# Up projections of three SwiGLU FFNs computed two chunks at a time, with Strassen's seven products on the first two k tiles

## The diff under test

It acts on the first FFN of the second layer and the second FFN of both layers. There the chunks 1+2, 3+4, 5+6 and 7+8 are done in pairs, and the products of k tiles 0 and 1, 2 token tiles and 2 chunks (a 2x2 by 2x2 product of blocks, eight block products) are formed by Strassen's seven in Winograd's variant: VectorE makes four sums of weight blocks (`up_weight_sums`) and, once for each FFN, four sums of token blocks (`up_token_sums`), and both are split into hi and lo as the operands are. The partial sums are passed between banks: ScalarE copies product 1 from one bank to another (`m1_seed`) and two intermediate sums to SBUF (`u2_copy`, `u3_copy`), VectorE adds these into banks (`m5_seed`, `u3_add`). The other six k tiles are as before, and the units of a pair hold k tiles 0 and 1 of both chunks, 2 to 5 of one chunk, 6 and 7 of both, 2 to 5 of the other. Product 1 of a pair is issued before the last token tile of the chunk ahead of it.

```diff
+    UP_PAIRS = (1, 3, 5, 7)
+
+    def up_pair_no(l, f, c):
+        return len(UP_PAIRS) * (2 * l + f - 1) + UP_PAIRS.index(c)
+
+    def paired(l, f, c):
+        return (l, f) != (0, 0) and c in UP_PAIRS
+
...
+            def two_chunk_parts(u, src, l, a, c):
+
+                dst = w_raw[:, u % SLOTS, :].rearrange("p (k c g n) -> p k c g n", k=2, c=2, g=2)
+                return [(dst[:, k, :, g, :],
+                         src[l, :, a + k, g * FF + c * HC:g * FF + (c + 2) * HC].rearrange("p (c n) -> p c n", c=2))
+                        for k in range(2) for g in range(2)]
...
                 for c in range(FC):
+                    if paired(l, f, c):
+                        u = base + 2 * c
+                        pieces = two_chunk_parts(u, src_in, l, 0, c)
+                        unit(u, at, pieces[:2])
+                        for dst, src in pieces[2:]:
+                            sp.dma_start(dst, src).then_inc(second_k_landed, 16)
+                        unit(u + 1, at, pair_parts(u + 1, src_in, l, 2, c * HC, c * HC + FF))
+                        pieces = two_chunk_parts(u + 2, src_in, l, 6, c)
+                        unit(u + 2, at, pieces[:2])
+                        for dst, src in pieces[2:]:
+                            sp.dma_start(dst, src).then_inc(last_k_landed, 16)
+                        unit(u + 3, at, pair_parts(u + 3, src_in, l, 2, (c + 1) * HC, (c + 1) * HC + FF))
+                    if (l, f) != (0, 0) and (c in UP_PAIRS or c - 1 in UP_PAIRS):
+                        continue
...
-                if e and e[0] == "singles":
+                if e and e[0] == "singles" or up_singles(at.l, u)[1]:
                     act.copy(w_hi[:, u % SLOTS, 0:GN], w_raw[:, u % SLOTS, 0:GN])
                     act.copy(w_hi[:, u % SLOTS, 2 * GN:n], w_raw[:, u % SLOTS, 2 * GN:n]).then_inc(w_split_hi, 1)
...
+                        if paired(l, f, c):
+                            act.wait_ge(unit_done, at.at(2 * UNITS, 2 * SLOTS + 2 * (base + 2 * c + 2) + 1))
...
                                        scale=rstd[:, V_F2 if f else V_X, t:t + 1]).then_inc(gate_ready, 1)
+                        if t == 0 and paired(l, f, c + 1):
+                            m1_seed(c + 1)
                     if c >= 2:
                         hidden_hi(c - 2)
-                    split_hi(base + 2 * c + 4, at)
+                    if paired(l, f, c + 1):
+                        u2_copy(c + 1)
+                    if not paired(l, f, c) or not paired(l, f, c + 2):
+                        split_hi(base + 2 * c + 4, at)
+                    if paired(l, f, c + 1):
+                        u3_copy(c + 1)
                     if c == FC - 1:
...
                     split_hi(base + 2 * c + 5, at)
+                    if paired(l, f, c + 1) and paired(l, f, c + 3):
+                        split_hi(base + 2 * (c + 3), at)
+                        sums_hi(c + 3)
...
+                def m1_seed(c):
+                    n = up_pair_no(l, f, c)
+                    act.wait_ge(m1_done, n + 1)
+                    act.copy(acc[c % 3][1][:, :], acc[c % 3][0][:, :]).then_inc(m1_seeded, 1)
+
+                def u2_copy(c):
+                    n = up_pair_no(l, f, c)
+                    act.wait_ge(m6_done, n + 1)
+                    act.copy(u2_sum, acc[c % 3][1][:, :]).then_inc(u2_copied, 1)
+
+                def u3_copy(c):
+                    n = up_pair_no(l, f, c)
+                    act.wait_ge(m7_done, n + 1)
+                    act.copy(u3_sum, acc[c % 3][1][:, :]).then_inc(u3_copied, 1)
...
+                def sums_hi(c):
+
+                    at = Layer(l)
+                    act.wait_ge(ut_ready, up_pair_no(l, f, c) + 1)
+                    if c == UP_PAIRS[0]:
+                        act.wait_ge(unit_done, at.at(2 * UNITS, 2 * SLOTS + 2 * (base - 1) + 2))
+                    else:
+                        act.wait_ge(unit_done, at.at(2 * UNITS, 2 * SLOTS + 2 * (base + 2 * (c - 2)) + 2))
+                    act.copy(t_hi, t_raw).then_inc(ut_hi_ready, 1)
+
+                def up_token_hi():
+
+                    act.wait_ge(us_raw_ready, 2 * l + f)
+                    act.copy(us_parts[:, :, 0, :], us_raw.rearrange("p (a s) -> p a s", a=2)).then_inc(us_hi_ready, 1)
+
+                if (l, f) != (0, 0):
+                    up_token_hi()
+                    sums_hi(UP_PAIRS[0])
+                    weights_to(base + 3, Layer(l))
+                    act.wait_ge(rstd_ready, Layer(l).at(6, 7 if f else 2))
...
+                up_c = up_singles(at.l, u)[1]
+                if up_c == UP_PAIRS[0]:
+                    up_weight_sums(u, at)
...
+            def up_weight_sums(u, at):
+
+                w = w_raw[:, u % SLOTS, :].rearrange("p (i j n) -> p i j n", i=2, j=2)
+                s = t_raw.rearrange("p (c n) -> p c n", c=4)
+                dve.wait_ge(w_landed[u % SLOTS], at.at(32 * (UNITS // SLOTS), 32 * (u // SLOTS + 1)))
+                dve.wait_ge(second_k_landed, 32 * (up_pair_no(at.l, *up_singles(at.l, u)) + 1))
+                steps.link(dve.tensor_tensor(s[:, 0:2, :], w[:, :, 1, :], w[:, 0, :, :], ALU.subtract))
+                steps.link(dve.tensor_tensor(s[:, 2, :], w[:, 1, 1, :], s[:, 0, :], ALU.subtract))
+                dve.tensor_tensor(s[:, 3, :], w[:, 1, 0, :], s[:, 2, :], ALU.subtract).then_inc(ut_ready, 1)
+
+            def up_token_sums():
+
+                h = xg[:, :, 0:2 * P].rearrange("p t (k s) -> p t k s", k=2)
+                s = us_raw.rearrange("p (i s) -> p i s", i=4)
+                n = steps.mark(dve.tensor_tensor(s[:, 0, :], h[:, 1, 0, :], h[:, 1, 1, :], ALU.add))
+                dve.tensor_tensor(s[:, 2, :], h[:, 0, 0, :], h[:, 1, 0, :], ALU.subtract)
+                steps.wait(n)
+                steps.link(dve.tensor_tensor(s[:, 1, :], s[:, 0, :], h[:, 0, 0, :], ALU.subtract))
+                dve.tensor_tensor(s[:, 3, :], h[:, 0, 1, :], s[:, 1, :], ALU.subtract).then_inc(us_raw_ready, 1)
...
+                    if paired(l, f, c + 1):
+                        m5_seed(c + 1)
+                    if paired(l, f, c) and paired(l, f, c + 2):
+                        sums_lo(c + 2)
...
+                    if paired(l, f, c + 1):
+                        first_split()
+                        u3_add(c + 1)
+                        if paired(l, f, c + 3):
+                            up_weight_sums(base + 2 * (c + 3), at)
...
+                    if paired(l, f, c + 1) and paired(l, f, c + 3):
+                        split_lo(base + 2 * (c + 3), at)
...
+                def m5_seed(c):
+                    dve.wait_ge(u2_copied, up_pair_no(l, f, c) + 1)
+                    o = acc[(c + 1) % 3]
+                    dve.tensor_tensor(o[0][:, :], o[1][:, :], u2_sum, ALU.add).then_inc(m5_seeded, 1)
+
+                def u3_add(c):
+                    dve.wait_ge(u3_copied, up_pair_no(l, f, c) + 1)
+                    o = acc[(c + 1) % 3]
+                    dve.tensor_tensor(o[1][:, :], o[1][:, :], u3_sum, ALU.add).then_inc(u3_added, 1)
+
+                def sums_lo(c):
+                    dve.wait_ge(ut_hi_ready, up_pair_no(l, f, c) + 1)
+                    dve.tensor_tensor(t_lo, t_raw, t_hi.bitcast(F32), ALU.subtract).then_inc(ut_split, 1)
+
+                def up_token_lo():
+                    dve.wait_ge(us_hi_ready, 2 * l + f)
+                    dve.tensor_tensor(us_parts[:, :, 1, :], us_raw.rearrange("p (a s) -> p a s", a=2),
+                                      us_parts[:, :, 0, :].bitcast(F32), ALU.subtract).then_inc(us_ready, 1)
...
+                if (l, f) != (0, 0):
+                    up_token_lo()
+                    sums_lo(UP_PAIRS[0])
+                    weights_to(base + 3, Layer(l))
...
+                    if g == G_FFN2:
+                        up_token_sums()
                     update(b, 1, 0, u_end + 2, pairs[1], factor, at)
                     weights_to(u_end + 4, at)
...
+                def into(o, s_hi, s_lo, w_h, w_l, first=False, last=False):
+
+                    pe.matmul(o, s_hi, w_h, start=first, stop=False, skip_group_check=True)
+                    pe.matmul(o, s_hi, w_l, start=False, stop=False, skip_group_check=True)
+                    return pe.matmul(o, s_lo, w_h, start=False, stop=last, skip_group_check=True)
+
+                def plain(o, u, at_w, k, t, first=False, last=False):
+
+                    cols = slice(at_w * GN, (at_w + 1) * GN)
+                    rows = slice(t * P, (t + 1) * P)
+                    return into(o, xT_hi[:, k, rows], xT_lo[:, k, rows], w_hi[:, u % SLOTS, cols], w_lo[:, u % SLOTS, cols], first, last)
+
+                def up_sum(i):
+
+                    return [us_parts[:, i // 2, q, (i % 2) * P:(i % 2 + 1) * P] for q in range(2)]
+
+                def summed(o, at_w, stationary, first=False):
+
+                    cols = slice(at_w * GN, (at_w + 1) * GN)
+                    return into(o, *stationary, t_hi[:, cols], t_lo[:, cols], first)
+
```

(100 more changed lines are left out.)

## The program it belongs to

```python
D_MODEL, SEQ, DEPTH, D_FF = 1024, 256, 2, 2816

def rmsnorm(x, g):
    xf = x.astype(jnp.float32)
    y = xf * lax.rsqrt(jnp.mean(xf * xf, axis=-1, keepdims=True) + EPS)
    return (y * g.astype(jnp.float32)).astype(x.dtype)

def swiglu_ffn(h, w_in, w_out):
    g, u = jnp.split(h @ w_in, 2, axis=-1)
    return (jax.nn.silu(g) * u) @ w_out

for l in range(DEPTH):
    x = x + 0.5 * swiglu_ffn(rmsnorm(x, norm_ffn1[l]), ffn1_w_in[l], ffn1_w_out[l])
    ...
    x = x + 0.5 * swiglu_ffn(rmsnorm(x, norm_ffn2[l]), ffn2_w_in[l], ffn2_w_out[l])
```

## Where the time went without the edit

| | |
|---|---|
| median of three runs | 1097.7 us |
| the profiled execution's own time | 1095.27 us |
| its span | 1093.4 us |
| TensorE (PE) busy | 1081.8 us, 99% |
| VectorE (DVE) busy | 820.2 us, 75% |
| ScalarE (ACT) busy | 577.0 us, 53% |
| chain that ended last | PE 88%, DVE 3%, DMA 3%, ACT 2%, POOL 1%, issue 1% |
| granted TensorE clock | 0.999 |

### Profiler output for the unedited kernel

How to read it: one execution, slowest core, us unless ns; L and a number is a source line. 1 busy time by engine, 2 the same in 40 slices (tenths; PEclk the granted TensorE clock), 3 DMA queues, 4 the chain that set the end, 5 groups by cost and what they waited for, 6 DMA issues and landing times.

```text
span 1093.4 us, 14359 instructions
## 1 busy us (share of the span) xinstructions
PE 1081.8 (99%) x5314; PEld 911.8 (83%) x5314; DVE 820.2 (75%) x1015; ACT 577.0 (53%) x656; POOL 391.8 (36%) x774
## 2 busy tenths in 40 slices
PE   8999999999999999999999999999999999999997
PEld 6888888889898888888878888788988988888886
DVE  6686798799767766668776667878997767666796
ACT  6454454854565544446454444567455555444544
POOL 0687722000000057673226868030000002677800
PEclk9999999999999999999999999999999999999999
DMA  8976557644553477655766764675445436666462
GB/s 277 294 246 215 167 192 256 210 155 149 197 194 116 147 219 225 210 186 182 259 214 209 229 209 150 220 249 193 154 169 187 177 123 197 217 216 217 144 222 107
DMA packets 180722, 215.94 MB, mean 197 GB/s; under 512 B 19088, under 2 KB 138540, under 8 KB 180652
## 3 DMA queue, kind: packets, MB, share of 16 engines
q1 hardware_dynamic: 155324, 200.55, 55.4%
q0 software_dynamic: 24064, 13.16, 4.4%
q10 hardware_dynamic: 1264, 1.32, 0.4%
HBM read 200.79 MB, written 1.05 MB: 185 GB/s over the span
## 4 chain that ended last, share of the span: by engine, by line
PE 88%; DVE 3%; DMA 3%; ACT 2%; issue 1%; POOL 1%; SPq 0%; ACTq 0%; DVEq 0%
PE acc L1640 24%; PE acc L1642 23%; PE acc L1641 23%; PE acc L1656 3%; PE acc L1657 3%; PE acc L1658 3%; PE turn L1517 2%; DMA w_raw<-in_ffn_w_out 2%; ACT w_hi L510 1%; POOL kT L463 1%; DVE w_lo L909 1%; DMA w_raw<-in_ffn_w_in 1%; PE acc L1582 1%; PE acc L1738 1%; PE acc L1737 1%
## 5 line engine op out<-in xcount | busy, mean ns | idle before, releaser
L909 DVE TENSOR_TENSOR w_lo<-w_raw,w_hi 128x2048 fp32r<-128x2048 f32 (+1 forms) x190 | 426.9, 2250 | 165.0 <-ACT w_hi L510 164.3
L510 ACT CAST w_hi<-w_raw 128x2048 fp32r<-128x2048 f32 (+1 forms) x190 | 356.2, 1875 | 195.2 <-PE acc L1642 135.1
L463 POOL DMA_DIRECT2D kT<-kT x704 | 344.3, 498 | 145.7 <-DVE kT L1057 106.8
L1640 PE MATMUL acc<-w_hi,xT 128*128 128x512 f32 x808 | 316.8, 392 | 0.0
L1642 PE MATMUL acc<-w_hi,xT 128*128 128x512 f32 x808 | 314.7, 389 | 0.0
L1641 PE MATMUL acc<-w_lo,xT 128*128 128x512 f32 x808 | 314.4, 389 | 0.0
L1642 PEld LDWEIGHTS acc<-w_hi,xT 128*128 128x128 f32 x808 | 151.7, 188 | 32.0
L1640 PEld LDWEIGHTS acc<-w_hi,xT 128*128 128x128 f32 x808 | 151.7, 188 | 31.1 <-DVE w_lo L909 0.4
L1641 PEld LDWEIGHTS acc<-w_lo,xT 128*128 128x128 f32 x808 | 151.8, 188 | 30.9
L1640 PE MATMUL acc<-w_hi,hT 128*128 128x512 f32 x432 | 170.3, 394 | 1.3 <-DVE w_lo L909 1.2
L1642 PE MATMUL acc<-w_hi,hT 128*128 128x512 f32 x432 | 168.4, 390 | 0.0
(11 more groups left out here) (218 smaller groups left out, 1228.4 us busy)
## 6 DMA issues: line engine op xcount, KB each, us to landing
w_raw<-in_ffn_w_in SPq DMA_DIRECT2D x172, 512.0 KB, 4.8
w_raw<-in_ffn_w_out SPq DMA_DIRECT2D x80, 512.0 KB, 4.4
w_raw<-in_mix_w_in SPq DMA_DIRECT2D x32, 512.0 KB, 4.7
w_raw<-in_xattn_wkv SPq DMA_DIRECT2D x32, 512.0 KB, 4.6
kT<-kT POOLq DMA_DIRECT2D x704, 16.0 KB, 3.4
w_raw<-in_mix_w_out SPq DMA_DIRECT2D x16, 512.0 KB, 4.1
w_raw<-in_xattn_wq SPq DMA_DIRECT2D x16, 512.0 KB, 4.5
w_raw<-in_xattn_wo SPq DMA_DIRECT2D x16, 512.0 KB, 4.3
```

The costliest lines, as they stand in the source:

```text
L463: pool.dma_start(hfeat[B * q:B * q + B, g % 2, a * RUN:(a + 1) * RUN], hblk[B * a:B * a + B, g % 2, q * RUN:(q + 1) * RUN]).then_inc(hfeat ...
L510: act.copy(w_hi[:, u % SLOTS, 0:n], w_raw[:, u % SLOTS, 0:n]).then_inc(w_split_hi, 1)
L909: dve.tensor_tensor(w_lo[:, u % SLOTS, 0:n], w_raw[:, u % SLOTS, 0:n], w_hi[:, u % SLOTS, 0:n].bitcast(F32), ALU.subtract).then_inc(w_spli ...
L1640: pe.matmul(o, hi, wh, start=((first is True or first == ("tile", t)) and i == 0), stop=False)
```

## Expected

TensorE was taken to set the pace where the change acts; -8.2 us saved plus 7 us of waits at FFN starts gave -1.2 us, so 1096.0 us, between 1090.5 and 1101.5 (faster 0.45, same 0.32, slower 0.23).

## Measured

New time over old: 1.0023, so close to no change.

The changed kernel takes 1099.5 us (median of 8 runs, 1098.1 to 1101.8) against 1097.6 us before: a ratio of 1.0023, 95% interval 1.0014 to 1.0032. It is slower by 1.9 us, where 1096.0 us was forecast. On a second occasion it was 1098.6 us against 1097.0, ratio 1.0013 (1.0004 to 1.0022).

The account below looks back on a forecast made before the run.

Parts of the forecast that it names:

- the saving, 12 x 0.68 = 8.2 us: Pairs of three FFNs: 31 block products instead of 32, 0.68 us saved per pair, 8.2 us in all.
- TensorE sets the pace: Where the change acts, TensorE is busy without a gap; all 8.2 us saved lie on the path unless new waits arise.
- VectorE fits into the pairs, narrowly: Within pairs: about 19.3 us of VectorE work in a 21.1 us period, so next to no TensorE waits.
- Where an FFN begins TensorE waits for the sums and the split: Start of three FFNs: split ends near 918.6, wanted at 916.7; 2 us wait, some 2.3 with seed, 7 us altogether.
- The FFN in which more slack was hoped for: FFN starts other than the last FFN's: a little more gain if those two begin with more slack; no size given.
- The prediction's -1.2: Whole kernel: saving of 8.2 us against 7 us of waits at FFN starts, net -1.2 us.
- The way to slower that was named: In pairs: VectorE, near 92%, can't keep its order; each pair waits another 0.5 us, 1102 us; slower overall given 0.23.

Follow-up runs that it names:

- three pairs: Changed kernel with three pairs per FFN instead of four, chunks 1 and 2 as before the change, first weight sums in chunk 1: 1095.6 us against 1097.0, ratio 0.9989.

## Afterwards

### Why the prediction was wrong

**The main cause of the loss is the weight sums ahead of each FFN's first pair.** With them, their cast and their split left out in the three FFNs, and all else of the change kept, the kernel took 1091.1 us against 1097.0 before. So the pairs are worth 5.9 us net, and this work at the start of the FFNs turns that into a loss of 1.6 to 1.9: it costs 8 to 9 us, by the ratios of 0.9938 and 1.0013 to 1.0023. In the changed kernel TensorE waits 1.6, 2.9 and 1.6 us ahead of the first pair's first product, whose weights are split on VectorE behind three weight sums; without the sums 0.3 us of that was left.

Most of this was forecast. **The step that failed is the saving, 12 x 0.68 = 8.2 us; the traces show 12 x 0.49 = 5.9.** With this term alone put right the prediction's sum is -5.9 + 7 = +1.1 us: slower, as measured. Point by point:

- *TensorE sets the pace, and every block product saved is saved on the path.* Right. From the second pair on, the trace shows no wait inside the pairs, and a pair takes the same 21.27 us each time.
- *Twelve block products save 12 x 0.68 = 8.2 us.* The number of matmuls was right (36 fewer). But the first dozen block products of a pair take 0.695 us instead of 0.680, so a pair takes 21.27 us and not 31 x 0.68 = 21.08. Against the 21.76 us of two chunks before it saves 0.49 us, and twelve save 5.9. The term was 2.3 us too large. With the first pair's weight sums left out the three up projections were 5.6 us shorter than before, which bears the 5.9 out (0.3 us went to a wait). Why the spacing is wider isn't known: waits that are already met, signals to a semaphore and a change of bank at each block product, each put alone into the kernel before, left it at 0.680 (one execution). The trace of the kernel before has the wider spacing too, in stretches of two or three block products.
- *VectorE fits into the pairs, narrowly.* Right: it is busy 88% there (92% was estimated), and TensorE has no wait.
- *Where an FFN begins TensorE waits for the sums and the split: 2 us each, 7 us with what stands behind.* Right in mechanism. In distances between matmuls, less the usual 0.23, it was 1.7 + 3.1 + 1.7 = 6.5 us, plus 0.1 to 0.2 us in two of the three for the copy of product 1. That the total came out near 7 is in part luck: two waits were shorter than forecast and one longer. The FFN in which more slack was hoped for had less: TensorE wants the first product there 1.4 us after the sums begin (558.56 and 559.95 us), in the last FFN 2.7 us after. The trace of the kernel before has this: VectorE came to the splits 8.3 us after that FFN's first matmul, and 6.0 us after it in the other two.
- *Nothing was put down for the clock.* The 2.9 us wait is followed by the granted clock at half. With eight matmuls put into that wait the clock stayed up and the kernel took 1097.8 instead of 1098.6 us: 0.8 us, with intervals that overlap. The mean granted clocks of the two make it 1.3 us (an estimate); two traces of the changed kernel show 1.4 and 2.9 us lost in single executions.
- *Nothing was put down for the down projections.* TensorE's waits for splits there are 3.0 us in the trace of after and 1.2 in that of before. The three down projections together take 178.1 us in the trace of the changed kernel, 178.4 in a second one and 178.0 without the first pair's weight sums, but 177.2 with eight matmuls in the long wait. Without pairs they take 176.6, and 176.9 in the kernel before with waits, signals and bank changes added in its up projections. I put the change's share at about 1 us, which was not isolated.

The sum with measured terms is -5.9 + 6.5 + 0.3 + 0.8 + 1 = +2.7 us; measured were +1.9 and +1.6. The prediction's -1.2 needed the full 8.2. A forecast whose net is the small difference of two terms of 7 and 8 us can't bear an error of a quarter in one of them.

The loss isn't spread evenly. In the up projections of the second FFNs of both layers saving and wait cancel: 120.1 us before and after. In the first FFN of the second layer, with the long wait and the low clock behind it, the up projection took 124.1 and 122.6 us in two traces of the changed kernel, against 120.3.

The way to slower that was named, VectorE falling behind in every pair by 0.5 us, did not happen. Leaving the first pair of each FFN unpaired took the three waits away and gave 1095.6 us against 1097.0, with nine pairs saving 4.4 us. Of these 1.7 went to a wait of 0.56 us for the sums in each FFN and, in the one boundary where the trace shows them on the path, about 0.9 to the token sums. Making the split first and the sums after moved the wait to the first product of sums, lengthened it (10.2 us in all), brought the half clock in all three FFNs and gave 1107.5 us.

### What to carry to other kernels

When a scheme saves work on the engine that sets the pace by adding work to another, cost its first instance apart from the steady ones: in the steady state the other engine's slack takes the work in, while at a stage's start the same work stands between a fresh input and the first product that needs it. Read that instance at each place where it comes, since the slack may differ: here the wait was 1.6 us at two places and 2.9 at the third. Count a long wait of TensorE as more than itself: in this case matmuls at half the clock came behind one of 2.1 us and not behind those of 1.6. And if the net is small against its terms, allow for a saved operation being worth less than its price in the old code: 2% on over a third of the block products cost more than a quarter of this gain.

### What the runs showed of the hardware

- The granted clock was 0.50 behind waits of TensorE of 2.91 us (changed kernel), 3.31 us and 2.58 us with another 0.71 us shortly after (split first, sums after), and 2.13 us (three pairs), there from 1.2 us after the turn on. It stayed at 1.00 behind waits of 1.57 and 1.58 us, behind 1.11 us after eight filling matmuls, and behind the 2.06 us at the very start of the kernel.
- Matmuls of 512 columns started 0.427 us apart at the low level and 0.227 at the high one. The page "TensorE: Matmul & The Clock Gate" of the Trainium skill gives, in Part 1, 426.7 ns back to back for 1.2 GHz, with which the trace agrees, and 215.7 for 2.4 GHz, which isn't reached in this trace.
- The same wait of 2.91 us was followed by 14 slow matmuls in one execution and by 6 in another of the same kernel.
- A stretch of back-to-back matmuls can run 2% slower (0.695 instead of 0.680 us for three) with the granted clock at 1.00 and no wait in the trace, at the same place in each pair of the traces.
